# Gate banks, norm order and an earlier load in a two-layer hybrid decoder trunk

### What is the reference?

```python
h = rms_norm(x, norm1[l])
z = h @ w_in[l]
x_pool, q, k, v, u_s, v_s, gates = jnp.split(z, splits, axis=-1)
y_a = pool_mixer(x_pool, w_pool[l], pool_scale[l]) @ w_proj_a[l]
q = apply_rope(rms_norm(q, q_norm[l]), cos, sin)
k = apply_rope(rms_norm(k, k_norm[l]), cos, sin)
y_b = swa_attention(q, k, v, sinks[l]) @ w_proj_b[l]      # window 128
y_c = spatial_gating(u_s, v_s, w_s[l], b_s[l], sgu_v_norm[l]) @ w_proj_c[l]
g = sigmoid(gates).reshape(B, S, 3, D_MODEL)
x = x + (g[:, :, 0] * y_a + g[:, :, 1] * y_b + g[:, :, 2] * y_c) @ w_out[l]
h = rms_norm(x, norm2[l])
gate, val = jnp.split(causal_dwconv(h @ w_up[l]), 2, axis=-1)
x = x + (silu(gate) * val) @ w_down[l]
```

### What does the change do?

It has six parts. (1) In the last tile of each layer the gates go round five banks (0, 1, 3, 4, 5), the FFN norm's squares and matmuls stand earlier (from gate 3 on TensorE, gate 2 on ScalarE), its VectorE part stands among the gates, the last branches are regrouped, and the first three output products are split so that their eighth matmul comes after seven of each. (2) Gates 0 and 1 of the second tile of each layer are issued ahead of the first tile's output stage, and in layer 0 the first two output products are split too. (3) The load of the second tile's x waits for the eighth square of the first norm, no longer for Wq. (4) 240 filler matmuls of 128 columns, whose results nothing reads, stand at ten places of the opening. (5) A stretch of `passage` is reordered. (6) The output banks of tiles 0 and 5 change accordingly.

```diff
+def gate_bank(tau, p):
+    return (0, 1, 3, 4, 5)[p % 5] if tau == NMT - 1 else p % 2
+def wout_bank(tau, c):
+    if tau == NMT - 1:
+        return (3, 4, 5, 2, 0, 1, 6, 7)[c]
+    return (6, 7, 0, 1)[c % 4] if tau == 0 else (6, 0, 7, 1)[c % 4]
...
+    def warm(b, n):
+        take(b)
+        for k in range(n):
+            t.matmul(ps[:, b, 0:128], lhsT=m.ones[:], rhs=m.ones[:], start=True, stop=True)
     def first_tile():
-        norm(n_mix(0, 0), 0, 8, 2)
+        norm(n_mix(0, 0), 0, 6, 2)
+        warm(0, 24)
+        norm(n_mix(0, 0), 6, 8, 2)
+        warm(0, 64)
         kv(0, 0)
+        warm(0, 40)
         kv(0, 1)
         q(0, 1)
         kv(0, 2)
+        warm(0, 8)
         tr(0, 0)
...
         tr(0, 1)
+        warm(0, 16)
         scores(0, 1, 0)
...
         pooled(0, 0)
+        warm(0, 44)
         tr(0, 2)
         norm(n_mix(0, 1), 1, 4, 1)
+        warm(0, 8)
         scores(0, 2, 0)
...
         gate(0, 0, 0)
+        warm(7, 10)
         tr(0, 3)
         pool_map(0, 0, 0, 2)
+        warm(7, 12)
         at(0, 2)
+        warm(7, 14)
         scores(0, 3, 0)
...
         sgu(0, 1)
-        wout(0, 0, 0)
-        wout(0, 0, 1)
+        gate(0, 1, 0)
+        gate(0, 1, 1)
+        wout(0, 0, 0, 0, 7)
+        wout(0, 0, 1, 0, 7)
+        wout(0, 0, 0, 7, 8)
+        wout(0, 0, 1, 7, 8)
         wout(0, 0, 2)
...
     def last_tile(l):
         tau = NMT - 1
-        for p in range(24):
-            if p in (9, 11, 13, 15):
-                norm(n_ffn(l, 0), p - 9, p - 7, 2)
+        for p in range(14):
+            if p in (3, 5, 7, 9):
+                norm(n_ffn(l, 0), p - 3, p - 1, 2)
             gate(l, tau, p)
-            if p:
+            if 0 < p < 13:
                 branch(l, tau, p - 1)
+        for p in range(14, 22):
+            gate(l, tau, p)
+            branch(l, tau, p - 2)
+        gate(l, tau, 22)
+        branch(l, tau, 20)
+        branch(l, tau, 21)
+        gate(l, tau, 23)
+        branch(l, tau, 22)
         branch(l, tau, 23)
-        for c in range(8):
+        for c in range(3):
+            wout(l, tau, c, 0, 7)
+        for c in range(3):
+            wout(l, tau, c, 7, 8)
+        for c in range(3, 8):
             wout(l, tau, c)
...
         gate(1, 0, 1)
         scores(1, 3, 0)
+        gate(1, 0, 2)
+        q(1, 4)
         scores(1, 3, 1)
+        kv(1, 4)
         pooled(1, 0)
-        gate(1, 0, 2)
+        gate(1, 0, 3)
         at(1, 2)
...
+        gate(1, 1, 0)
+        gate(1, 1, 1)
         sgu(1, 1)
         wout(1, 0, 0)
...
     def last_tile(l):
         tau = NMT - 1
         for p in range(24):
-            if p == 8:
+            if p == 2:
                 a.wait_ge(m.v_fn, NMT * (l + 1))
                 a.wait_ge(m.t_wp, 2 * NMT * (l + 1))
-            if p in (8, 10, 12, 14):
-                squares(n_ffn(l, 0), p - 8, p - 6)
-            elif p == 16:
+            if p in (2, 4, 6, 8):
+                squares(n_ffn(l, 0), p - 2, p)
+            elif p == 10:
                 rsqrt(n_ffn(l, 0), 2)
             gate(l, tau, p)
...
     def last_tile(l):
         tau = NMT - 1
-        for p in range(32):
-            if 17 <= p < 25:
-                norm(n_ffn(l, 0), p - 17, p - 16)
-            if 1 <= p <= 24:
-                gated(l, tau, p - 1)
-                added(l, tau, p - 1)
-            if p > 24:
-                wout(l, tau, p - 25)
-        wout(l, tau, 7)
+        for p in range(24):
+            gated(l, tau, p)
+            added(l, tau, p)
+            if 12 <= p < 21 and p % 3 != 2:
+                c = 2 * (p // 3 - 4) + p % 3
+                norm(n_ffn(l, 0), c, c + 1)
+        for c in range(8):
+            wout(l, tau, c)
+            if c in (1, 3):
+                norm(n_ffn(l, 0), 6 + c // 2, 7 + c // 2)
...
             load_x0(0)
-            y.wait_ge(m.d_q, 16)
+            y.wait_ge(m.a_mn, 8)
             for half in range(2):
                 load_xn(n_mix(0, 1), x0, tile_start(0, 1), half)
```

More of the change, by code:

```diff
@@ L48 @@
 DBANK = ((6, 7, 5, 6, 7, 5, 6, 7), (6, 7, 0, 6, 7, 0, 6, 7))
-WBANK = (6, 0, 7, 1, 6, 0, 7, 1)
 def tile_jobs(l, tau):
@@ L549, in gate @@
         G = 24 * T + p
-        b = p % 2
+        b = gate_bank(tau, p)
         take(b)
@@ L577, in branch, with wout @@
         held[b] = ((m.v_g, 40 * T + 5 * c + (1, 2, 4)[n]),)
-    def wout(l, tau, c):
+    def wout(l, tau, c, k0=0, k1=8):
         T, w = NMT * l + tau, tile_cols(l, tau)
[L581 to L587, removed]
+        b = wout_bank(tau, c)
+        if k0 == 0:
+            take(b)
+            if c == 0:
+                t.wait_ge(m.v_g, 40 * T + 35)
+            if tau == 0:
+                t.wait_ge(m.d_out[c], 16 * (l + 1))
+        for kc in range(k0, k1):
             if c == 0 and kc == 7:
@@ L590, in wout @@
             i = t.matmul(ps[:, b, 0:w], lhsT=m.Wout[c][:, kc, :], rhs=m.merged[:, kc, 0:w], start=(kc == 0), stop=(kc == 7))
-        i.then_inc(m.t_wo, 1)
-        held[b] = ((m.v_wo, 8 * T + c + 1),)
+        if k1 == 8:
+            i.then_inc(m.t_wo, 1)
+            held[b] = ((m.v_wo, 8 * T + c + 1),)
     def up(l, f, j):
@@ L766, in nrm @@
                 norm(n_mix(l, tau + 2), c0, c1, 2)
-        gate(l, tau, 0)
+        if tau > 1:
+            gate(l, tau, 0)
         blk(kv, 0)
         blk(q, 0)
-        gate(l, tau, 1)
+        if tau > 1:
+            gate(l, tau, 1)
         branch(l, tau, 0)
@@ L918, in passage @@
         scores(1, 3, 0)
+        gate(1, 0, 2)
+        q(1, 4)
         scores(1, 3, 1)
+        kv(1, 4)
         pooled(1, 0)
-        gate(1, 0, 2)
+        gate(1, 0, 3)
         at(1, 2)
-        pool_map(1, 0, 0, 2)
-        gate(1, 0, 3)
+        pool_map(1, 0, 0, 6)
+        gate(1, 0, 4)
         pv(1, 3)
-        pool_map(1, 0, 1, 3)
-        q(1, 4)
+        pool_map(1, 0, 1, 7)
+        branch(1, 0, 0)
         sgu(1, 0)
-        kv(1, 4)
         at(1, 3)
-        branch(1, 0, 0)
-        gate(1, 0, 4)
         branch(1, 0, 1)
@@ L1182, in gate @@
             a.wait_ge(m.v_g, 5 * ((G - 5) // 3) + (5, 3, 5)[(G - 5) % 3])
-        a.activation(out=m.th[G % 5][:, 0:w], in_=ps[:, p % 2, 0:w], func=AF.Tanh, scale=0.5).then_inc(m.a_g, 1)
+        a.activation(out=m.th[G % 5][:, 0:w], in_=ps[:, gate_bank(tau, p), 0:w], func=AF.Tanh, scale=0.5).then_inc(m.a_g, 1)
     def tap(l, f, j):
@@ L1444, in passage @@
         gate(1, 0, 0)
+        gate(1, 0, 1)
         exp(1, 3, 0)
@@ L1448, in passage @@
         exp(1, 3, 1)
-        gate(1, 0, 1)
+        gate(1, 0, 2)
         for k in range(3):
@@ L1732, in wout @@
             v.wait_ge(m.d_xr[c], 16 * (T + 1 - l))
-        v.scalar_tensor_tensor(out=x, in0=ps[:, WBANK[c], 0:w], scalar=0.5, in1=x, op0=ALU.mult, op1=ALU.add).then_inc(m.v_wo, 1)
+        v.scalar_tensor_tensor(out=x, in0=ps[:, wout_bank(tau, c), 0:w], scalar=0.5, in1=x, op0=ALU.mult, op1=ALU.add).then_inc(m.v_wo, 1)
     def tap(l, f, j, gv, k):
@@ L2044, in passage @@
         pv(1, 2)
+        norm(n_mix(1, 1), 6, 8)
         mask(1, 3, 0)
         vgate_sums(1, 0)
-        norm(n_mix(1, 1), 6, 7)
         mask(1, 3, 1)
-        norm(n_mix(1, 1), 7, 8)
         vgate_weigh(1, 0)
```

### What does the profiler show before the change?

How to read it: one execution, slowest core, us unless ns; L and a number is a source line. 1 busy time by engine, 2 the same in 40 slices (tenths; PEclk the granted TensorE clock), 3 DMA queues, 4 the chain that set the end, 5 groups by cost and what they waited for, 6 DMA issues and landing times.

```text
span 1918.6 us, 37259 instructions; the slowest of 8 cores (1903.0 to 1918.6 us)
## 1 busy us (share of the span) xinstructions
PE 1854.0 (97%) x11763; PEld 1063.7 (55%) x11797; DVE 1371.3 (71%) x2556; ACT 919.2 (48%) x1569; POOL 177.8 (9%) x167
## 2 busy tenths in 40 slices
PE   4789999999999999999998999999999999999999
PEld 2465555655555555555555755556575555555555
DVE  5766677775795959495976866777658676868684
ACT  3554463553362626262644545635435454546362
POOL 4211011012200000000113110110120000000000
PEclk9889999999999999999999999999999999999999
DMA  9952202208993030302964422022299721222102
GB/s 187 177 105 70 82 22 79 87 2 178 182 189 116 1 112 1 89 25 69 180 135 81 89 70 88 22 75 81 53 192 188 132 67 45 63 49 58 53 19 58
DMA packets 106317, 171.27 MB, mean 89 GB/s; under 512 B 8976, under 2 KB 75792, under 8 KB 106128
## 3 DMA queue, kind: packets, MB, share of 16 engines
q0 software_dynamic: 32000, 63.68, 21.3%
q1 hardware_dynamic: 72832, 104.51, 19.4%
q10 hardware_dynamic: 1296, 0.69, 0.1%
HBM read 197.88 MB, written 34.64 MB: 121 GB/s over the span
## 4 chain that ended last, share of the span: by engine, by line
PE 93%; DMA 3%; DVE 1%; issue 1%; ACT 1%; DVEq 0%; POOL 0%; SPq 0%; ACTq 0%; POOLq 0%
PE ps L604 34%; PE ps L557 17%; PE ps L617 16%; PE ps L590 6%; PE ps L575 6%; PE ps L426 3%; PE ps L413 3%; PE ps L394 2%; PE ps L543 2%; PE ps L440 2%; DMA xr<-xw 1%; PE ps L463 1%; DMA xna<-xw 1%; DMA Wq<-wq 1%; PE ps L477 1%
## 5 line engine op out<-in xcount | busy, mean ns | idle before, releaser
L604 PE MATMUL ps<-hF,Wup 128*128 128x438 bf16 (+3 forms) x3520 | 659.9, 346 | 0.0
L1744 DVE SCALAR_TENSOR_TENSOR acc<-ps,vecs_s,acc 128x436 f32<-128x436 f32 (+3 forms) x880 | 532.9, 651 | 55.6 <-ACT acc L1193 53.2
L1193 ACT ACTIVATE acc<-ps,vecs_s 128x436 f32<-128x436 f32 (+3 forms) x440 | 308.7, 703 | 459.9 <-PE ps L604 454.3
L604 PEld LDWEIGHTS ps<-hF,Wup 128*128 128x128 bf16 x3520 | 345.1, 98 | 301.0
L557 PE MATMUL ps<-hM,Wgp 128*128 128x384 bf16 (+3 forms) x2304 | 393.7, 315 | 3.6 <-ACT th L1183 3.6
L617 PE MATMUL ps<-gT,Wdn 128*128 128x436 bf16 (+3 forms) x1760 | 318.6, 341 | 0.0
L557 PEld LDWEIGHTS ps<-hM,Wgp 128*128 128x128 bf16 x2304 | 223.8, 99 | 126.8 <-issue 7.8
L617 PEld LDWEIGHTS ps<-gT,Wdn 128*128 128x128 bf16 x1760 | 170.0, 97 | 144.1 <-issue 0.5
L1712 DVE SCALAR_TENSOR_TENSOR th<-th,ps 128x384 f32<-128x384 f32 (+3 forms) x288 | 149.3, 519 | 123.8 <-PE ps L575 111.3
L1183 ACT ACTIVATE th<-ps 128x384 f32<-128x384 f32 (+3 forms) x288 | 132.3, 463 | 154.6 <-PE ps L557 116.7
L1762 DVE TENSOR_TENSOR xf<-ps,xf 128x436 f32<-128x436 f32 (+3 forms) x80 | 47.6, 597 | 162.5 <-PE ps L617 157.0
(11 more groups left out here) (144 smaller groups left out, 1571.3 us busy)
## 6 DMA issues: line engine op xcount, KB each, us to landing
Wup<-wup POOLq DMA_DIRECT2D x44, 512.0 KB, 25.5
Wgp<-wgp POOLq DMA_DIRECT2D x16, 1024.0 KB, 26.2
x<-xr SPq DMA_DIRECT2D x72, 192.0 KB, 1.9
Wdn<-wdn POOLq DMA_DIRECT2D x16, 704.0 KB, 61.0
xr<-xw SPq DMA_DIRECT2D x40, 192.0 KB, 5.2
xf<-x SPq DMA_DIRECT2D x32, 218.0 KB, 3.0
x<-xf SPq DMA_DIRECT2D x32, 218.0 KB, 2.1
xf<-x SPq DMA_DIRECT2D x32, 205.0 KB, 4.5
```

The source lines that it names most:

```text
L604: i = t.matmul(ps[:, b, 0:w], lhsT=m.Wup[j][:, gv, kc, :], rhs=m.hF[:, kc, 0:w], start=(kc == 0), stop=(kc == 7))
L1193: a.activation(out=m.acc[:, v % 3, gv, 0:w], in_=ps[:, (2 * v + gv) % 5, 2:2 + w], func=AF.Identity, scale=m.vecs[:, l, 62 + ch * 3 + 2:62 ...
L1744: v.scalar_tensor_tensor(out=acc, in0=ps[:, (2 * q + gv) % 5, k:k + w], scalar=m.vecs[:, l, 62 + ch * 3 + k:62 + ch * 3 + k + 1], in1=acc, ...
```

### How long did it take before?

| what | value |
| --- | --- |
| median of 3 timed runs | 2061.63 us (1920.04 to 2105.0) |
| the profiled execution's own time | 1919.63 us |
| its span, slowest core (core 0) | 1918.6 us |
| spans of cores 0 to 3; 4 to 7 | median 1917.2; 1908.6 us |
| TensorE busy | 1854.0 us, 97% |
| VectorE, ScalarE, GpSimd busy | 1371.3, 919.2, 177.8 us |
| chain that ended last: TensorE, DMA | 93%, 3% |

### Did it help?

The edit saved 1.1% of the run time.

The changed kernel took 1898.05 us (median of 9 runs, 1895.98 at the lowest). Its ratio to the kernel before is 0.9888, with a 95% interval of 0.9873 to 0.9903; against the 1920 us of the kernel before (its profiled execution took 1919.63) that is 21.5 us less (0.0112 x 1920). The medians of before, 2061.63 and later 1992.71 us, hold disturbed runs and are no base for it; the ratio leaves those out.

A forecast was written before the change was run, and what follows sets the result against it. TensorE, busy for 97% of the time, was taken to bound the kernel. Opening 4, first output stage 3, passage 1 and last tiles 5 sum to 13 us off 1919.6, giving 1906 us, range 1895 to 1918.

The forecast's parts named there:

- the first output stage: First output stage: the 3.6 us wait is filled by two gates that are only moved; 3 us with some clock.
- The opening: Start of the kernel: early x should end the 4.9 us diffT wait, fillers spare slow clock; net 4 us after costs.
- The last tiles: Last tiles of both layers: five banks, earlier norm and split outputs should remove about 5 us of TensorE idle time.
- The kind of price: Opening: 1.5 MB of early x compete with the loads of Wkv and Wq, estimated at 2 us lost.
- The 3 us of clock: Opening: fillers in waits should spare part of the stretch granted 0.80 of the clock, counted as 3 us.
- The passage: The reordered passage: claimed to win 1 us.
- The way to slower: Early x delays weights beyond the old wait, fillers on the path, ScalarE blocked in last tile: 1926 us; over 2% slower 0.02.

### Why was the prediction right in its direction and too small in its size?

**The sum.** The forecast was 13 us less, 1906 us, with nothing over 2%. The kernel got 21.5 us faster, to 1898 us, a ratio of 0.9888 (0.9873 to 0.9903). The gain is a sum of places at which TensorE, the engine that bounds the kernel at 97% busy, stood idle or ran at half clock, and no single one is the cause. The two large ones are the first output stage of each layer with two gates moved ahead of it, 5.7 + 1.6 = 7.3 us, and the last tile of each layer, 3.3 + 5.8 = 9.1 us. The opening gave 4.6 us. With the two gates alone put back behind the output stages the ratio was 0.9931, and so it was with the old last tiles alone put back, 8.2 us lost each time. The stretches concerned grew by 8.0 and by 7.4 us.

**The step that failed most: the first output stage, put at 3 us.** It gave 5.7 us in layer 0. The forecast saw the wait of 3.6 us and added almost nothing for the clock. But with the wait TensorE's granted clock fell from 1.00 to 0.50, the lower of its two levels (1.2 and 2.4 GHz), for 7 us, and the stage's 64 output products took 9.67 us where they take 7.25 at full clock. With the gates back in their old place the products took 8.8 to 10.1 us again, 10.02 on the slowest core. With 64 filler matmuls in the wait they took 7.26 us, though the fillers compute nothing. The Trainium skill, in TensorE: Matmul & The Clock Gate, "What's actually happening", has the half rate as the default that only activity lifts; the trace agrees, with 10.02 against 7.26 us for the same products. The loss of 4.8 us in that stretch is some 2.5 us of clock, and the rest is the wait. That leaves 0.9 of the 5.7 us. It may come from x of the third tile, which landed at 120.5 us before and at 114.7 now (median of the cores); on core 0 TensorE waited 2.6 us for its squares before and 0.3 us now. No run shows this alone. The forecast also left out the same stage of layer 1, where the moved gates gave 1.6 us by filling a wait of 1.8 us for attn_tm. The run that put them back lost 3.2 us there, as on five of its eight cores the clock fell behind that wait too.

**The last tiles, put at 5 us for both layers: right mechanism, undersized.** They gave 3.3 and 5.8 us. The forecast added up 1.3 us idle in one stretch of layer 0, and 2.3 and 1.9 in two of layer 1. It left out the next stretch of layer 0, with another 1.6 us idle:

```profile
490.00:500.00 10.00, 8.44 (x52) 4.78 (x50) 6.59 (x12) 0.98 (x2) 6.21 (x9) 1.00 1.08 161
```

It also left out, in layer 1, the half clock that came with the wait of 2.3 us on six of the eight cores (42.0 us for the tile, against 40.3 on the other two). Five banks removed the waits for the tanh (a gate product could not start before the tanh two gates back had emptied its bank), 1.7 and 2.3 us. The earlier norm, the regrouped branches and the split products together removed the waits for the last merges, 1.6 and 1.8 us. Neither half alone is the gain: with the new order on two banks the kernel's ratio was 0.9917.

**The opening, put at 4 us net: the size right by luck, the parts wrong.** It gave 4.6 us in the median of the cores, but 0.5 us on core 0, from whose trace the forecast was made. TensorE's wait of 4.9 us for diffT, which ScalarE writes, was indeed ScalarE standing at the squares of the second tile, whose x had not come. Asked for at 18.5 instead of 28.6 us, x no longer held ScalarE up, and that wait went. The kind of price was foreseen, and its size was not. On core 0 Wq took 22.5 us to land instead of 18.1 and Wx 27.5 instead of 20.3, and TensorE now waits 1.7 and 2.2 us for them, 3.9 us where 2 were estimated; three other cores wait 2.2 to 2.7 us for Wq, and four for neither. In the Trainium skill, DMA: Bandwidth & Descriptors, "Issuing engines are not separate DMA queues" says that transfers started by different engines interleave on the same 16 DMA engines; those four durations agree. With x late again Wq took 19.7 and Wx 22.6 us on core 0, and the opening was 2 to 3 us longer. The 3 us of clock that the forecast gave to the fillers do not belong to them: without all 240 the kernel's ratio was 0.9882, the same within its interval, and the products behind the diffT wait ran at full speed with no filler near, because the wait itself had shrunk to 0.96 us. Early x gave the clock back there. The fillers hold it up around 30 us, but what ends the wait there is a load.

**The passage, put at 1 us: nothing.** From the last `up` product of layer 0 to the tanh of gate 12 of layer 1 it took 101.3 us before and 101.2 now. The reordering removed the wait of 2.8 us for ex and left new ones in its place, 2.1 us for attnT and 1.1 for vraw (before, then changed):

```profile
PE ps L463 <- ACT ex L1132: 2.8, 1, 2.8
```

```profile
PE ps L586 <- ACT attnT L1188: 2.1, 1, 2.1
PE ps L500 <- DVE vraw L1749: 1.1, 1, 1.1
```

**The way to slower** that the forecast named (weights delayed more than the old wait, fillers on the path, ScalarE stuck at x in the last tile) did not come. The weights were delayed, at 3.9 us on core 0 less than the old wait of 4.9. The fillers cost nothing that shows: the kernel without them has the same ratio. And with the squares from gate 2 on, TensorE had no wait for the tanh in either last tile.

**What stays open.** Before and after were profiled on one chip, the experiments on two others, so 1 us or so of the opening may be the chip's. What the fillers would be worth with x late was not measured apart from that. With late x and the fillers in, the opening took 113.2 us against 115.7 in the kernel before, 2.5 us across chips, and the products behind diffT ran at full clock there as well, so the fillers may be worth something once x is late. The moved gates, the two split output products of layer 0 and its bank order were only taken back together, and so were the norm's place, the regrouping and the splits of the last tile. Five banks with the old order of the last tile were not run. The passage was 1 to 2 us longer in the kernel with fillers in the wait (102.6 us) and in the one on two banks (102.2 us), which ran on a third chip, without a cause that the record shows.

### What carries over to other kernels?

When TensorE bounds a kernel, price a wait by what runs behind it too: look up the granted clock after the wait and the duration of the same product at full clock elsewhere in the trace. Here a wait of 3.6 us cost some 2.5 us more in the products that followed, and the cheapest remedy was real work that was ready anyway, moved forward; fillers gave back the clock but not the wait. Add up idle time over all stretches of a stage and all layers before giving it a number, and take fillers out again once the wait that they were meant for has gone.

### What did the runs show of the hardware that was not expected?

A wait of the same length does not always cost the same. In the last tile of layer 1 before the change, core 0 and core 1 both waited 2.3 us for the tanh. Core 0 kept a clock of 1.00, core 1 fell (same columns as above, core 0 first):

```profile
1424.00:1428.00 4.00, 1.69 (x17) 1.30 (x15) 1.43 (x4) 3.11 (x6) 0.38 (x1) 1.00 1.05 170
```

```profile
1424.00:1428.00 4.00, 3.23 (x16) 2.36 (x17) 2.22 (x6) 1.28 (x4) 0.46 (x1) 0.61 1.07 144
```

The tile took 40.3 us on core 0 and 42.0 on core 1, and over all cores 40.3 twice and 42.0 six times. With the old last tile put back into the changed kernel it was some 40.2 us on six cores and 41.9 on two. So the traces do not tell ahead on which cores a wait of 2.3 us also costs clock; where it does, it costs 1.7 us more.

The column of the granted clock has to be checked against durations near the start. From 25 to 50 us before the change it reads 1.00, yet these eight products of 512 columns took 3.57 us, which at full clock take 1.89:

```profile
28.27 3.57 PE L413 MATMUL ps<-Wkv,hM 128*128 128x512 bf16 x8 [2.69 <-DVE qkg L1603]
```

On the first chip, and on one die of it only, the traces also show stretches near 0.81, of 4 to 8 us each and nearly all in the FFN with TensorE never idle. They add up to 61 to 72 us per core of that die before and to 43 to 65 us in the changed kernel:

```profile
1483.00:1491.00 8.00, 8.00 (x40) 4.14 (x39) 6.81 (x13) 5.44 (x11) 0.00 (x0) 0.82 1.07 206
```

The other chips' traces have almost none (7.7 us on two cores, in the kernel without fillers), and the kernel before runs there in 1911 us instead of 1920. On core 0 the stretches at 0.81 add up to 72.2 us before and 43.3 in the changed kernel. The difference is worth up to 5.4 us of its 22.0 us shorter span, nearly all of it in FFN stretches whose program the change leaves alone. On the die without such stretches the median span fell by 23.6 us, from 1908.6 to 1885.0. So a single core's span is a poor measure here, and across chips the ratios compare, not the times.
